# Shared down product behind the eighth pair, four banks for the first gathers, halved weights for the last two pairs, h copied ahead of the gates

## The edit

The shared expert's down weights go into `lnp` and not into slot 0, which takes the down weights of expert 4 at once; the product itself comes after the second octet. The parameters of the second norm are fetched after the last gate/up product. The first eight gathers go to four banks, and the first gate/up product takes their copies one by one. The gate weights of the routing are computed after the first selection matrix. The gate/up weights of the last two pairs are transferred in halves of the contraction, and TensorE starts on the first half. In each pair ScalarE copies the turned h before the turned gates. The loop over octets on TensorE is split to hold this. Renamed semaphores, bank arguments and the new homes of small tiles are left out below.

```diff
         p_sb = sb("p_sb", [P, 2, 512])
         pt_sb = sb("pt_sb", [P, 2, 512])
-        pe_sb = sb("pe_sb", [P, CMP_LEN])
-        negmax = sb("negmax", [P, 2, 8])
-        rsum = sb("rsum", [P, NT, 8])
-        wgt = sb("wgt", [P, NT, 8])
-        gates = sb("gates", [P, NT, 24])
...
+        negmax = over("negmax", [P, 2, 8], F32, home["h1"] + 128)
+        rsum = over("rsum", [P, NT, 8], F32, home["h1"] + 192)
...
@@ -241,8 +244,7 @@
         sil = mflat[:, 1280:1536]
         h_sb = mflat[:, 1536:1792]
         comb = pt_sb
...
@@ -380,7 +384,7 @@
                     sp.wait_ge(experts_done, 1)
                 load_gate_up(0, A[pre + "sh_gate"], A[pre + "sh_up"])
-                load_down(0, A[pre + "sh_down"])
+                expert_down(0, 4)
                 expert_gate_up(1, 0)
...
+                sp.wait_ge(ln_used, 2 * l + 1)
+                sp.dma_start(lnp[:, :, :], A[pre + "sh_down"].rearrange("(j p) d -> p j d", p=P)).then_inc(sh_down_in, 16)
...
+                def halved_gate_up(which):
+                    for half in range(2):
+                        ks = slice(4 * half, 4 * half + 4)
+                        for b in range(2):
+                            s, e = 2 * which + b, E_N - 4 + 2 * which + b
+                            for m, src in enumerate((weights("gate", e), weights("up", e))):
+                                sp.dma_start(wgu(s)[:, m, ks], src.rearrange("(p k) f -> p k f", k=KD)[:, ks]).then_inc(
+                                    S[f"late_in{which}" if half else f"gu_in{s}"], 16)
...
                     gate_up_done(w, 1)
                     expert_gate_up(1, 5)
                     expert_gate_up(2, 6)
-                    down_done(w, 0)
-                    expert_down(0, 4)
                     down_done(w, 1)
...
-                    with sp.Fori(1, 14) as i:
+                    with sp.Fori(1, 13) as i:
                         for q in (2, 3):
                             pair_down(w, i, q)
                             pair_gate_up(w, i, q + 1)
+                    pair_down(w, 13, 2)
+                    pair_gate_up(w, 13, 3)
+                    pair_down(w, 13, 3)
+                    gate_up_done(w, PAIRS - 3)
+                    halved_gate_up(0)
                     pair_down(w, 14, 2)
-                    pair_gate_up(w, 14, 3)
+                    gate_up_done(w, PAIRS - 2)
+                    halved_gate_up(1)
                     pair_down(w, 14, 3)
...
                 pool.dma_start(mring[:, s, 512:576], A[pre + "router_bias"].partition_broadcast(P)).then_inc(chunk_in[s], 16)
-                norm_params(l, 2, 2 * l + 1)
                 pool.wait_ge(x_ready, (2 * l + 1) * NT)
                 pool.wait_ge(part_ready, NT * (l + 1))
                 pool.tensor_tensor(xl[1][:, :, :], x[:, 1, :].rearrange("p (i k) -> p k i", k=KD), xh[1][:, :, :].bitcast(F32),
                                    ALU.subtract).then_inc(rest_ready, 1)
+                pool.wait_ge(L[l]["gu_full"], PAIRS)
+                norm_params(l, 2, 2 * l + 1)
...
@@ -977,7 +1002,7 @@
                 shared(1, 0, [0])
                 route(1)
                 shared(1, 0, [1])
-                shared(0, 1)
+                shared(0, 1).then_inc(sh_gate, 1)
                 shared(1, 1).then_inc(sh_gu, 1)
...
-                def gate_up(oct, slots, buf, j):
-                    pe.wait_ge(S["xg_even"], oct * 4 + 4)
-                    pe.wait_ge(S["xg_odd"], oct * 4 + 4)
+                def gate_up(oct, slots, buf, j, late=None, piecewise=False):
+                    if not piecewise:
+                        pe.wait_ge(S["xg_even"], oct * 4 + 4)
+                        pe.wait_ge(S["xg_odd"], oct * 4 + 4)
+                    else:
+                        pe.wait_ge(S["xg_odd"], oct * 4 + 1)
                     for s, v in slots:
                         pe.wait_ge(S[f"gu_in{s}"], v * 32)
                     for k in range(KD):
+                        if piecewise:
+                            pe.wait_ge(S[("xg_even", "xg_odd")[k % 2]], oct * 4 + (k // 2 + 1))
+                        if late is not None and k == KD // 2:
+                            pe.wait_ge(S[late[0]], late[1])
                         for b, (s, _) in enumerate(slots):
                             c = j * P + b * CAP
                             ins = mm(bank[1][b * CAP:(b + 1) * CAP, :], xg[buf][k][:, c:c + CAP], wgu(s)[:, :, k, :],
...
                     pe.wait_ge(S["ht_copied"], at + 1)
                     for s, v in slots:
-                        pe.wait_ge(S[f"dn_in{s}"], v * 16)
+                        pe.wait_ge(S[f"dn_in{s}"], (v - 1 if s == 0 else v) * 16)
...
                     copied((l, "rank"))
+                    gather(1, bank[1], 0)
+                    pe.wait_ge(sh_silu, l + 1)
+                    gather(2, s_bank[0], 0)
+                    pe.wait_ge(sh_h, l + 1)
+                    gather(3, s_bank[1], 0)
+                    pe.wait_ge(S["xg_even"], oct * 4 + 1)
+                    gather(4, bank[0], 0)
+                    pe.wait_ge(S["xg_even"], oct * 4 + 2)
+                    gather(5, s_bank[0], 0)
+                    pe.wait_ge(S["xg_odd"], oct * 4 + 2)
+                    gather(6, s_bank[1], 0)
+                    pe.wait_ge(S["xg_even"], oct * 4 + 3)
+                    gather(7, bank[0], 0)
                     pe.wait_ge(S["selg_ready"], w * PAIRS + 1)
-                    turn_sel().then_inc(S["sel0_full"], 1)
-                    pe.wait_ge(sh_silu, l + 1)
-                    gather(1, s_bank[0], 0)
-                    for k in range(2, KD):
-                        pe.wait_ge(S[("xg_even", "xg_odd")[k % 2]], oct * 4 + k // 2)
-                        gather(k, (bank[0], s_bank[0])[k % 2], 0)
-                    pe.wait_ge(S["sel0_copied"], w + 1)
-                    gate_up(oct, ((1, w * RELOADS + 1), (2, w * RELOADS + 1)), 0, 0)
+                    pe.wait_ge(S["xg_odd"], oct * 4 + 3)
+                    turn_sel(s_bank[0]).then_inc(S["sel0_full"], 1)
+                    gate_up(oct, ((1, w * RELOADS + 1), (2, w * RELOADS + 1)), 0, 0, piecewise=True)
...
                         slots = ((0, w * (RELOADS - 1) + (turn + 1)), (1, w * RELOADS + (turn + 1)))
                     if not (first and j == 0):
-                        gate_up(oct, slots, buf, j)
+                        pe.wait_ge(S["st_copied"], w * (PAIRS - 1) + (o * 4 + j))
+                        gate_up(oct, slots, buf, j, (f"late_in{half}", w * 64 + 64) if last and j >= 2 else None)
...
+                def shared_down():
+                    pe.wait_ge(sh_down_in, 16 * (l + 1))
+                    for j in range(2):
+                        for t in range(NT):
+                            for n in range(2):
+                                mm(bank[4 + 2 * t + n][:, :], h_sh[j][:, t * P:(t + 1) * P],
+                                   lnp[:, j, n * 512:(n + 1) * 512], start=False, stop=False, skip_group_check=True)
+                def first_octs(w):
+                    for j in range(4):
+                        pair(w, 0, 0, j, first=True)
+                    for j in range(4):
+                        pair(w, 1, 1, j)
...
                 residual(1)
...
+                first_octs(0)
+                shared_down()
...
                 with pe.Fori(0, windows) as w:
-                    for j in range(4):
-                        pair(w, 0, 0, j, first=True)
-                    with pe.Fori(0, 3) as h:
+                    with pe.Fori(0, 2) as h:
                         for odd in range(2):
                             for j in range(4):
-                                pair(w, h * 2 + (1 + odd), 1 - odd, j)
+                                pair(w, h * 2 + (2 + odd), odd, j)
+                    for j in range(4):
+                        pair(w, 6, 0, j)
...
-                act.wait_ge(sh_gu, l + 1)
-                act.activation(sil_sh, s_bank[0][:, :], ACT.Silu).then_inc(sh_silu, 1)
+                act.wait_ge(sh_gate, l + 1)
+                for j in range(2):
+                    ins = act.activation(h_sh[j], s_bank[0][:, j * T:(j + 1) * T], ACT.Silu)
+                ins.then_inc(sh_silu, 1)
                 act.wait_ge(routed, l + 1)
                 windows = act.value_load(nwin_i[0:1, 0:1], min_val=1, max_val=4)
...
                     act.wait_ge(S["ht_full"], at + 1)
+                    turned(half, 0).then_inc(S["ht_copied"], 1)
                     if not (last and j == 3):
-                        turned(half, 1)
-                    turned(half, 0).then_inc(S["ht_copied"], 1)
+                        turned(half, 1).then_inc(S["st_copied"], 1)
...
                 with act.Fori(0, windows) as w:
                     take_xg(w * OCTS, 0, 0, bank[0])
+                    take_xg(w * OCTS, 2, 0, s_bank[0])
+                    take_xg(w * OCTS, 4, 0, bank[0])
+                    take_xg(w * OCTS, 6, 0, s_bank[1])
```

(88 more changed lines are left out.)

## The computation

```python
def moe_ffn(x, w_router, router_bias, w_gate, w_up, w_down, ws_gate, ws_up, ws_down):
    scores = jax.nn.sigmoid((xt @ w_router).astype(jnp.float32))
    choice = scores + router_bias
    ...                       # top 4 of 8 groups, then top 8 experts of those
    w = jnp.take_along_axis(scores, e_idx, axis=-1)
    w = w / jnp.sum(w, axis=-1, keepdims=True) * ROUTED_SCALE
    ...
        h = jax.nn.silu(xb @ w_gate[e]) * (xb @ w_up[e])      # D 1024, FF 256
        return (h @ w_down[e]) * gate[:, None]
    ...
    shared = (jax.nn.silu(xt @ ws_gate) * (xt @ ws_up)) @ ws_down
    return (routed + shared)

x = layer_norm(DN_ALPHA * x + mixer(x), *ln1)
x = layer_norm(DN_ALPHA * x + moe_ffn(x, ...), *ln2)
```

## Baseline

| quantity | value |
|---|---|
| median of three runs | 1349.13 us (1348.36 to 1351.11) |
| the profiled execution | 1352.02 us, span 1350.2 us |
| TensorE matmul busy | 1234.3 us, 91% of the span |
| VectorE, ScalarE busy | 388.3 us, 285.8 us |
| HBM traffic in the steady expert slices | 415 to 419 GB/s |
| one weight transfer | 1024.0 KB, 126 each of gate, up and down |
| gate/up products of the second and third pair, layer 0, begin at | 223.92 us, 237.98 us |
| last gate/up product begins at | 666.13 us (layer 0), 1322.39 us (layer 1) |
| last scatter matmul ends at | 681.5 us (layer 0), 1337.8 us (layer 1) |

### Profiler output for the unedited kernel

How to read it: one execution, slowest core, us unless ns; L and a number is a source line. 1 busy time by engine, 2 the same in 40 slices (tenths; PEclk the granted TensorE clock), 3 DMA queues, 4 the chain that set the end, 5 groups by cost and what they waited for, 6 DMA issues and landing times.

```text
span 1350.2 us, 17205 instructions
## 1 busy us (share of the span) xinstructions
PE 1234.3 (91%) x6506; PEld 568.2 (42%) x6506; DVE 388.3 (29%) x857; ACT 285.8 (21%) x714; POOL 29.7 (2%) x39
## 2 busy tenths in 40 slices
PE   7987999999999999998879999999999999999985
PEld 3565584343333333333334557543433333333332
DVE  1566371212212111221132535321222221122113
ACT  0243321222121112211110333121212111221111
POOL 1100010000000000000001000000000000000000
PEclk9999999999999999999989999999999999999998
DMA  8830176899999999999974416579999999999993
GB/s 331 265 122 10 66 308 264 338 415 417 417 418 418 417 418 418 418 416 418 404 305 167 140 54 271 220 292 417 416 417 418 417 416 419 418 418 417 418 417 150
DMA packets 83904, 449.09 MB, mean 333 GB/s; under 512 B 7024, under 2 KB 7152, under 8 KB 50576
## 3 DMA queue, kind: packets, MB, share of 16 engines
q1 hardware_dynamic: 74976, 414.04, 75.4%
q0 software_dynamic: 8880, 34.38, 7.3%
HBM read 447.34 MB, written 1.05 MB: 332 GB/s over the span
## 4 chain that ended last, share of the span: by engine, by line
PE 38%; issue 38%; DMA 18%; DVE 3%; ACT 2%; SPq 1%; ACTq 0%; DVEq 0%; POOLq 0%
DMA ring<-in_l_exp_up_dram 16%; PE bank L1027 11%; PE bank L591 9%; PE bank L910 4%; PE bank L1038 3%; DMA mring<-in_l_w_qkv_dram 1%; PE bank L615 1%; PE bank L641 1%; PE bank L1060 1%; PE bank L602 1%; SPq L365 1%; PE bank L930 1%; PE bank L992 1%; DMA mring<-in_l_w_in_dram 1%; ACT ring L1180 1%
## 5 line engine op out<-in xcount | busy, mean ns | idle before, releaser
L1027 PE MATMUL bank<-ring,xg 128*64 128x512 f32 x2016 | 452.5, 594 | 35.1 <-DMA ring<-in_l_exp_up_dram 33.2
L1027 PEld LDWEIGHTS bank<-ring,xg 128*64 128x64 f32 x2016 | 154.1, 137 | 327.3 <-issue 293.2
L1038 PE MATMUL bank<-ring,pt_sb 128*64 128x512 f32 x1008 | 233.8, 598 | 30.3 <-ACT pt_sb L1333 30.1
L1778 DVE SCALAR_TENSOR_TENSOR mix<-bank,gate_of,mix 128x256 f32<-128x256 f32 x64 | 31.0, 484 | 425.7 <-ACT mix L1325 425.7
L1792 DVE TENSOR_TENSOR yl<-bank,yh 128x512 fp32r<-128x512 f32 x128 | 88.5, 692 | 182.3 <-ACT yh L1339 182.3
L591 PE MATMUL bank<-mring,xT 128*128 128x512 f32 (+1 forms) x320 | 135.7, 582 | 3.8 <-DMA mring<-in_l_w_in_dram 1.7
L1038 PEld LDWEIGHTS bank<-ring,pt_sb 128*64 128x64 f32 x1008 | 69.3, 136 | 152.0 <-issue 134.3
L1339 ACT ACTIVATE yh<-bank 128x512 fp32r<-128x512 f32 x128 | 76.4, 597 | 207.9 <-PE bank L1038 207.9
L1325 ACT ACTIVATE mix<-bank 128x256 f32<-128x256 f32 x64 | 24.6, 384 | 447.2 <-PE bank L1027 447.2
L591 PEld LDWEIGHTS bank<-mring,xT 128*128 128x128 f32 x320 | 60.7, 196 | 71.3 <-issue 68.7
L1786 DVE COPY xg<-bank 128x512 f32<-128x512 f32 x64 | 44.3, 692 | 142.8 <-PE bank L992 142.1
(11 more groups left out here) (220 smaller groups left out, 862.7 us busy)
## 6 DMA issues: line engine op xcount, KB each, us to landing
ring<-in_l_exp_gate_dram SPq DMA_DIRECT2D x126, 1024.0 KB, 15.3
ring<-in_l_exp_up_dram SPq DMA_DIRECT2D x126, 1024.0 KB, 17.3
ring<-in_l_exp_down_dram SPq DMA_DIRECT2D x126, 1024.0 KB, 18.3
mring<-in_l_w_qkv_dram POOLq DMA_DIRECT2D x5, 2048.0 KB, 9.4
mring<-in_l_w_out_dram POOLq DMA_DIRECT2D x4, 2048.0 KB, 8.8
mring<-in_l_w_in_dram POOLq DMA_DIRECT2D x3, 2048.0 KB, 15.7
ring<-in_l_sh_gate_dram SPq DMA_DIRECT2D x2, 1024.0 KB, 4.9
ring<-in_l_sh_up_dram SPq DMA_DIRECT2D x2, 1024.0 KB, 7.5
```

Of the source, the lines that this page charges most:

```text
L1027: ins = mm(bank[1][b * CAP:(b + 1) * CAP, :], xg[buf][k][:, c:c + CAP], wgu(s)[:, :, k, :], start=(k == 0), stop=(k == KD - 1))
L1038: ins = mm(s_bank[n][b * CAP:(b + 1) * CAP, :], comb[:, buf, j * P + b * CAP:j * P + (b + 1) * CAP], wd(s)[:, j, n * 512:(n + 1) * 512], s ...
L1778: stt(h_sb, bank[1][:, FF:2 * FF], gate_of[:, j:j + 1], sil, ALU.mult, ALU.mult).then_inc(S["h_ready"], 1)
```

## Expected

Weight transfers were taken to set the end of each layer's expert stage. Opening 8.5 us and tail 3 us a layer, 2 x (8.5 + 3) = 23 us less, gave 1326 us, range 1317 to 1337.

## On the chip

Faster: a run takes 1.6% less time than it did.

| quantity | before | after |
|---|---|---|
| median | 1350.12 us (1348.36 to 1351.84) | 1328.64 us (1325.06 to 1330.35) |
| ratio | | 0.9835, 95% interval 0.9811 to 0.9858 |
| profiled span | 1350.2 us | 1328.0 us |
| third pair's gate/up product ends, layer 0 | 245.0 us | 233.0 us |
| last gate/up product ends, layer 0 | 673.2 us | 659.4 us |

What follows compares the result with a forecast made beforehand.

Steps and rivals of the forecast that it cites:

- What bounds it: Expert stage: a pair's weight transfers take 15.0 to 15.3 us, TensorE begins a pair every 14.1 us, so transfers set the end.
- The copies of h and gates: In each pair, copying h first shortens a step of TensorE, which only adds slack; no gain was counted.
- Opening, 8.5 us a layer: Start of each expert stage: gathers about 3 us earlier, 7.0 us shared product moved, 1 to 2 us off: about 8.5 us.
- slots that would be tight behind the eighth pair: Where the shared product comes back: 1 to 2 us taken off the opening's gain, most of the 7 us hidden.
- Tail, 3 us a layer: Last gate/up product, 7.1 us: with halved weights its first half runs before the last bytes land, about 3 us a layer.
- Routing chain unchanged: Before the first gather the chain stays as long: five gate operations leave, two products and the window count enter.
- The way in which it would have been slower: Shared product costs 7 us in the saturated stretch, norm parameters come 6 us late: 26 us in both layers, 1352 us; slower 0.04.

## Looking back

### Why the prediction held

The prediction said 1326 us, 23 us less than before; measured are 1328.6 us and 21.5 us.

**The main cause.** In each layer the expert weights come in at 417 GB/s without a pause once TensorE has opened enough slots, so the stage ends a nearly fixed stretch after that: from the end of the third pair's gate/up product to the last gate/up bytes it was 421.1 and 420.4 us before the change and 422.7 and 423.1 us after it. In the opening the transfers stood still while TensorE did 7.0 us of shared down product that nobody needed yet. Moving that product behind the eighth pair is worth 13.4 us of the 21.5: with it alone back in the opening the kernel took 1342.0 us. Left out altogether the kernel took 1326.95 us, so in its new place it costs at most a few microseconds of its 14; by the traced executions it costs 0.2 and 0.4 us. The halved weights of the last two pairs give 6.2 us (5.3 by the traces) and four banks for the first gathers about 3.6 (3.3 by the traces). The order of ScalarE's copies gives nothing that the times resolve (1328.64 us with the gates copied first).

**What bounds it: right.** It was put at 15 us of transfers a pair against 14.1 us of TensorE. The copies of h and gates show it best: with the gates first TensorE waited 14.6 us for ScalarE in layer 0, with h first 3.6 us, and the median stayed the same; the wait for weights had grown by 9.2 us instead. The prediction put this step at nothing. The traces put it at 0.7 to 0.8 us a layer, and 1.7 us more in layer 0, where one down product took 5.35 us and not 3.65 at a granted clock of 0.83. The Trainium skill, "Perfetto Trace Analysis", section "Identifying the Most-Contended Engine", says that a high share of busy matmul time is a poor sign of how near TensorE is to its limit, and points to the use of HBM where transfers are in question. The trace agrees: TensorE was busy 91% of the span before and is 93% now, and it is the transfers that set the pace.

**Opening, 8.5 us a layer: right in sum, in part by luck.** With the shared product put back the kernel took 13.4 us longer and with two banks 3.6 us, which is 17.0 us, 8.5 a layer. Inside, two sizes were off in opposite directions. The third pair's product was to end 9.5 us earlier (its terms, 3 and 7.0 us, add up to 10). Counted from the layer's own rank products it ended 11.2 us earlier in layer 0 and 10.2 in layer 1: the gathers gained 3.9 and 2.9 us and not 3, and a step from pair to pair took 13.6 us and not 14.1. The last bytes then landed only 9.6 and 7.4 us earlier, so 1.6 and 2.7 us were lost on the way. The prediction had taken off 1 to 2 us, for slots that would be tight behind the eighth pair. No gap is there: in the 10 us around the product the transfers ran at 418 GB/s. Of the loss, 0.5 and 1.0 us are the halved transfers. The rest is there also with all four parts undone and the product back in the opening (1.3 and 1.7 us against the kernel before), so it does not come from the product's new place; its cause stays open. The transfers have a gap earlier, 66 GB/s at 230 to 235 us, because now that the shared product is gone they catch up with TensorE before the third pair is done.

**Why 7 us disappear there.** The prediction said that TensorE, faster per pair, has made up a few microseconds by the eighth pair. The changed trace has TensorE busy 59.99 of the 60 us from 260 to 320 us: it has not caught up, and is still working off weights that have landed. It can fall 7 us further behind as long as it signals the slots before the transfers run out of issued work, and they did not run out. Without the product it catches up sooner and waits for weights instead, 6.6 us at 320 to 400 us against 0.7 us with it.

**Tail, 3 us a layer: right.** After the last bytes 3.65 us of product follow, where it was 7.09: 3.4 us less. The halves themselves land 0.5 and 1.0 us later than whole weights, which leaves 2.9 and 2.5 us, and the times give 6.2 us for both layers. The Trainium skill, "Perfetto Trace Analysis", section "DMA Optimizations", says that splitting transfers may let work start sooner, and names the case of DMA engines that are generally idle. Here they were saturated and the halves ran at 409 GB/s instead of 418, and it paid nevertheless, because the receiver began sooner.

**Routing chain unchanged: right.** From the rank products to the first gather it was 2.7 us and is 2.9.

**What kept the sum 1.5 us short.** The interval of the ratio puts the gain at 19 to 26 us, so 1.5 us are not resolved. The two traces show where time went. Up to the last scatter of each layer they differ by 13.0 and 10.9 us, counted from that layer's own rank products, together 23.9, and 2.6 us went between the layers, where the sum had no term. There TensorE works on the second chunk of layer 1's projection, first before, then after the change:

```profile
700.94 1.55 PE L591 MATMUL bank<-mring,xT 128*128 128x512 f32 x3 [0.79 <-DMA mring<-in_l_w_qkv_dram]
```

```profile
688.01 12.26 PE L616 MATMUL bank<-mring,xT 128*128 128x512 f32 x24 [3.12 <-DMA mring<-in_l_w_qkv_dram]
```

The chunk starts 0.9 us later with respect to the end of layer 0, and its 64 matmuls then take 29.4 us and not 27.7, because the granted clock was lower in their first microseconds. These are the windows from the start of the chunk on, before and after (the third number from the end is TensorE's granted clock, as a share of 2.4 GHz; the last is GB/s):

```profile
701.00:706.00 5.00, 5.00 (x12) 2.33 (x13) 0.39 (x1) 0.00 (x0) 0.00 (x0) 1.00 1.01 397
```

```profile
688.00:693.00 5.00, 4.99 (x8) 2.22 (x9) 0.00 (x0) 0.00 (x0) 0.00 (x0) 0.66 1.01 392
```

Whether the change causes this was not isolated. Kernels with most of the change lie on both sides: with the shared product early the wait was 3.01 us and the chunk took 29.4 us, with the gates copied first it was 0.92 us and 27.7 us.

**The way in which it would have been slower did not come.** The shared product was to cost its 7 us in the saturated stretch and the norm parameters to come 6 us late; the first cost about nothing and the second never held the norm up.

### What to carry to other kernels

Where transfers are saturated for a long stretch and the stage ends behind them, look for TensorE work in the opening that no transfer needs, and put it where landed weights wait for TensorE: the same 7 us cost 6.6 us a layer in one place and under 0.5 in the other. A wait that the profile shows on the busiest engine is worth removing only if no other wait takes its place; put the two waits of the engine side by side before believing the first. At the end of such a stretch, halve the last transfer, so that only half of the last product follows its landing, and halve no more than needed, as the halves came in more slowly here.

### What the runs showed of the hardware

A weight stream from HBM held 416 to 419 GB/s on one core for over 400 us in each layer, in 1,024 KB transfers. With the gate/up weights of the last two pairs in 512 KB transfers the rate at 625 to 655 us was 409 GB/s, and 418 with whole ones in the same window; the last bytes landed 0.5 and 1.0 us later.

In the eight traces the second chunk of layer 1's projection, 64 matmuls that wait for weights, goes two ways. In five of them TensorE had waited 0.8 to 1.8 us, the granted clock of the 5 us that follow was 1.00, and the chunk took 27.7 us. In three it had waited 3.0 to 3.4 us, the granted clock was 0.66, and the chunk took 29.4 us: a wait of TensorE cost 1.7 us on top of its own length.

TensorE's granted clock differed between otherwise equal stretches. In the kernel before it was 0.67 in the window of layer 0's first gathers, 195 to 200 us, in the midst of waits for copies; it was 1.00 there in the changed kernel, whose gathers follow each other. That is the lower level of 1.2 GHz for part of the window against 2.4 GHz throughout: the gathers' matmuls came every 0.21 us in the dip and every 0.12 us outside. It goes with what the gathers gained to the first gate/up product: 3.9 us in layer 0 (8.9 to 5.0) and 2.9 us in layer 1 (7.7 to 4.8), where the granted clock was 1.00 before as well. That the dip costs this one microsecond was not isolated. These are the two windows, before and after:

```profile
195.00:200.00 5.00, 3.75 (x18) 3.48 (x17) 1.97 (x4) 2.15 (x5) 0.00 (x0) 0.67 0.49 206
```

```profile
195.00:200.00 5.00, 4.42 (x30) 2.91 (x30) 3.58 (x7) 2.03 (x5) 0.00 (x0) 1.00 0.37 154
```
